# Routing in groups inside the output stage, dispatch with blocks on partitions, first expert weights loaded in dispatch

### Which function is being tuned?

```python
m = concat(rwkv_out, fox_out) @ w_out
x = layer_norm(ALPHA * x + m)                     # the output stage (mix)
scores = sigmoid(x @ router_w)                    # 32 scores per frame
sel = (scores + router_b).reshape(n, 4, 8)
g_idx = argmax(top_k(sel, 2)[0].sum(-1))          # best group by its two best experts
eidx = g_idx * 8 + top_k(sel[g_idx], 2)[1]        # two experts in it
gate = scores[eidx] / scores[eidx].sum()
# frames are sorted by expert into padded blocks; each block has one expert
y = (silu(hb @ w1[e]) * (hb @ w3[e])) @ w2[e]     # per block
x = layer_norm(ALPHA * x + sum of gate * y)       # combine
```

### Which lines change?

Routing is taken out of its own stage and done in `mix` for tiles 0 to 3, 4 to 7, 8 to 11, 12 to 14 and 15 to 16; the tile loop of `mix` is unrolled. In `dispatch` the expert of each half block is computed with half blocks on partitions and turned to one row by a matmul; the frame table is made transposed, in four pieces, and turned back; SyncE loads the first weights inside this stage, so the weight tiles and their semaphores live across both stages.

```diff
@@ mix @@
+        ROUTED = [(0, 4), (4, 8), (8, 12), (12, 15), (15, TILES)]
-            with eng.Fori(0, NT // 2) as j:
-                for slot in (0, 1):
-                    product(2 * j + slot + 1, 1 - slot, j + slot)
-                    tile(2 * j + slot, slot, j)
+            for t in range(NT):
+                product(t + 1, (t + 1) % 2, (t + 1) // 2)
+                tile(t, t % 2, t // 2)
...
+                for n, (lo, hi) in enumerate(ROUTED):
+                    if t == hi + 2:
+                        eng.wait_ge(counted, n + 1)
                 for c in range(KD):
                     mm = eng.matmul(SC[:, 0:EXPERTS], hT[:, c, :], rw[:, c, :], start=(c == 0), stop=(c == KD - 1))
                 mm.then_inc(*pe.done("score"))
+                for n, (lo, hi) in enumerate(ROUTED):
+                    if t == min(hi + 1, NT):
+                        ranks(n, lo, hi)
+
+            def ranks(n, lo, hi):
+                eng.wait_ge(picked, n + 1)
+                eng.wait_ge(*act.after("score", min(hi + 1, NT)))
+                if n:
+                    eng.wait_ge(counted, n)
...
+                        eng.matmul(SC[:, BEFORE + at:BEFORE + at + m], keep["before"][0:rows, :], rhs, start=True, stop=True)
+                        mm = eng.matmul(SC[:, TOTAL + at:TOTAL + at + m], keep["ones"][0:rows, :], rhs, start=True, stop=True)
+                mm.then_inc(ranked, 1)
...
+                for lo, hi in ROUTED:
+                    if t == hi - 1:
+                        eng.wait_ge(*act.after("score", t))
+                        eng.activation(score[:, lo:hi, :], keep["logits"][:, lo:hi, :], ACT.Sigmoid).then_inc(scored, 1)
...
+            def choose(n, lo, hi):
...
+            def count(n, lo, hi):
+                g, m = slice(lo, hi), (hi - lo) * EXPERTS
+                eng.wait_ge(ranked, n + 1)
+                eng.wait_ge(*act.after("score", min(hi + 1, NT)))
+                for t in range(lo, hi):
+                    eng.wait_ge(based, t + 1)
...
+                    eng.tensor_tensor(after_t, base[:, t, :], before_t, ALU.add).then_inc(based, 1)
+                eng.wait_ge(based, hi + 1)
+                eng.tensor_tensor(rank[:, g, :].rearrange("p t e -> p (t e)"), SC[:, BEFORE:BEFORE + m],
+                                  base[:, g, :].rearrange("p t e -> p (t e)"), ALU.add).then_inc(counted, 1)
+                eng.wait_ge(counted, n + 1)
+                for i in (0, 1):
+                    at(eng.tensor_tensor(prod[:, g, i, :], pick[:, g, i, :], rank[:, g, :], ALU.mult))
+                at(eng.tensor_reduce(keep["rank"][:, g, :], prod[:, g, :, :], AX_X, ALU.add))
+
+            def route_behind(t):
+                for n, (lo, hi) in enumerate(ROUTED):
+                    if hi < TILES and t == hi + 1:
+                        count(n, lo, hi)
+                for n, (lo, hi) in enumerate(ROUTED):
+                    if t == min(hi, NT):
+                        choose(n, lo, hi)
+                if t == NT:
+                    count(len(ROUTED) - 1, *ROUTED[-1])
...
                 eng.tensor_tensor(h[:, slot, :], z[:, :], offset[:, :], ALU.add).then_inc(*dve.done("out"))
+                route_behind(t)
@@ dispatch @@
+            at(eng.tensor_tensor(cmp[:, :], end[:, :], col[:, :].broadcast_to([P, EXPERTS]), ALU.is_le))
+            at(eng.tensor_reduce(be_col[:, :], cmp[:, :], AX_X, ALU.add))
+            eng.tensor_scalar(be_col[:, :], be_col[:, :], float(EXPERTS - 1), None, ALU.min).then_inc(ends_known, 1)
             at(eng.tensor_tensor(first[:, :], end[:, :], nb[:, :], ALU.subtract))
+            eng.wait_ge(blocks_turned, 1)
+            at(eng.tensor_copy(be[:, :], blocks_row[0:1, 0:HALF_BLOCKS]))
...
+            for a, b in PIECES:
+                eng.tensor_tensor(in_row[:, a:b, :], count[:, :].unsqueeze(1).broadcast_to([P, b - a, P]),
+                                  partf[:, 1, a:b].unsqueeze(2).broadcast_to([P, b - a, P]), ALU.is_equal).then_inc(marked, 1)
...
+        @block.sync
+        def _(sp):
+            first_row, second_row = expert_loads(sp, io, keep)
+            sp.wait_ge(blocks_known, 1)
+            hold(sp, keep["e_sp_held"])
+            first_row(0, 0, "w1")
+            second_row(0, "w1")
+            first_row(0, 0, "w3")
+            second_row(0, "w3")
+            first_row(1, 1, "w1", "w3")
+            first_row(0, 0, "w2")
...
-                mm = eng.matmul(frames[:, 0:BLOCKS], in_row[0:rows, n, :], in_block[0:rows, n, :],
-                                start=(n == 0), stop=(n == N2 - 1))
+            eng.wait_ge(ends_known, 1)
+            eng.matmul(blocks_row[0:1, 0:P], be_col[:, :], keep["ident"][:, :], start=True, stop=True).then_inc(blocks_turned, 1)
+            for n, (a, b) in enumerate(PIECES):
+                eng.wait_ge(marked, n + 1)
+                for m in range(a, b):
...
+                    mm = eng.matmul(frames[0:BLOCKS, 0:P], in_block[0:rows, m, :], in_row[0:rows, m, :],
+                                    start=(m == 0), stop=(m == N2 - 1))
             mm.then_inc(placed, 1)
+            eng.wait_ge(frames_copied, 1)
+            eng.transpose(frames_back[:, 0:BLOCKS], turned[:, :], keep["ident"][0:BLOCKS, 0:BLOCKS]).then_inc(frames_turned, 1)
```

More of the change, by code:

```diff
@@ L44 @@
 FAR = -1e30
+SECOND = 2
 class Steps:
@@ L2184, in mix @@
         hT = sb("m_hT", [P, KD, P])
+        rb = sb("t_rb", [P, EXPERTS])
+        score, sel, selm, gm, both, rank, base = (sb("t_" + n, [P, TILES, EXPERTS]) for n in (
+            "score", "sel", "selm", "gm", "both", "rank", "base"))
+        top = sb("t_top", [P, TILES, GROUPS, 8])
+        gs, gbest, ebest = (sb("t_" + n, [P, TILES, 8]) for n in ("gs", "gbest", "ebest"))
+        gidx, eidx = sb("t_gidx", [P, TILES, 8], U32), sb("t_eidx", [P, TILES, 8], U32)
+        gid, gsum, ginv = (sb("t_" + n, [P, TILES]) for n in ("gid", "gsum", "ginv"))
+        pick = sb("t_pick", [P, TILES, 2, EXPERTS])
+        prod = sb("t_prod", [P, TILES, 2, EXPERTS])
+        graw = sb("t_graw", [P, TILES, 2])
+        ROUTED = [(0, 4), (4, 8), (8, 12), (12, 15), (15, TILES)]
+        BEFORE, TOTAL = 4 * EXPERTS, 8 * EXPERTS
+        assert all(hi - lo <= 4 for lo, hi in ROUTED)
         weights_loaded = sem("m_weights_loaded")
+        bias_loaded, scored, padded, ranked = sem("t_bias_loaded"), sem("t_scored"), sem("t_padded"), sem("t_ranked")
+        steps, chosen, based, picked, counted = (sem("t_" + n) for n in ("steps", "chosen", "based", "picked", "counted"))
         loaded = [sem(f"m_loaded{s}") for s in (0, 1)]
@@ L2291, in tile @@
                 mm.then_inc(*pe.done("score"))
+                for n, (lo, hi) in enumerate(ROUTED):
[6 more added lines that the diff above has]
+                    eng.wait_ge(counted, n)
+                for rows, a, z in ((P, lo, min(hi, NT)), (NEW, max(lo, NT), hi)):
+                    if a < z:
+                        at, m = (a - lo) * EXPERTS, (z - a) * EXPERTS
+                        rhs = both[0:rows, a:z, :].rearrange("p t e -> p (t e)")
+                        eng.matmul(SC[:, BEFORE + at:BEFORE + at + m], keep["before"][0:rows, :], rhs, start=True, stop=True)
+                        mm = eng.matmul(SC[:, TOTAL + at:TOTAL + at + m], keep["ones"][0:rows, :], rhs, start=True, stop=True)
+                mm.then_inc(ranked, 1)
             eng.wait_ge(keep["w_out_loaded"], 16)
@@ L2315, in tile @@
                 eng.wait_ge(*pe.after("score", t))
-                eng.copy(keep["logits"][:, bass.ds(t, 1), :], SC[:, 0:EXPERTS].unsqueeze(1)).then_inc(*act.done("score"))
+                eng.copy(keep["logits"][:, t, :], SC[:, 0:EXPERTS]).then_inc(*act.done("score"))
+                for lo, hi in ROUTED:
+                    if t == hi - 1:
+                        eng.wait_ge(*act.after("score", t))
+                        eng.activation(score[:, lo:hi, :], keep["logits"][:, lo:hi, :], ACT.Sigmoid).then_inc(scored, 1)
             ahead_over_tiles(eng, product, tile)
@@ L2321, in _, with at, over, row @@
         def _(eng):
+            count_of = [0]
+            def at(ins):
+                count_of[0] += 1
+                ins.then_inc(steps, 1)
+                eng.wait_ge(steps, count_of[0])
+            def choose(n, lo, hi):
+                m = hi - lo
+                def over(ap, rest):
+                    return ap.unsqueeze(2).broadcast_to([P, m, rest])
+                def row(ap):
+                    return ap.unsqueeze(1).broadcast_to([P, m, EXPERTS])
+                def maxima(done, values, best, index):
+                    for t in range(lo, hi):
+                        eng.max(out=best[:, t, :], in_=values[:, t, :]).then_inc(chosen, 1)
+                    eng.wait_ge(chosen, done + m)
+                    for t in range(lo, hi):
+                        eng.max_index(out=index[:, t, :], in_max=best[:, t, :], in_values=values[:, t, :])\
+                           .then_inc(chosen, 1)
```

(163 more changed lines are left out.)

39 lines of the change are left out of this document (8 added, 31 removed).

### What does the profiler show before the change?

How to read it: one execution, slowest core, us unless ns; L and a number is a source line. 1 busy time by engine, 2 the same in 40 slices (tenths; PEclk the granted TensorE clock), 3 DMA queues, 4 the chain that set the end, 5 groups by cost and what they waited for, 6 DMA issues and landing times. The chain is left out here.

```text
span 3971.7 us, 78593 instructions
## 1 busy us (share of the span) xinstructions
PE 3678.5 (93%) x30399; PEld 2207.2 (56%) x30400; DVE 1617.0 (41%) x3477; ACT 985.1 (25%) x1769; POOL 237.6 (6%) x347
## 2 busy tenths in 40 slices
PE   7999997999999999978999979965999999999988
PEld 4444447888888888864555644533333333333333
DVE  1222224666666667566777533343111111111107
ACT  2232222333333333315555421110000000000003
POOL 0000001000000000001111000000000000000005
PEclk9999998999999999989999989976999999999999
DMA  5111111000000000002211342214657666744328
GB/s 211 41 62 49 54 41 34 10 10 18 10 18 10 18 10 18 6 8 100 57 54 54 106 141 84 79 39 181 256 229 296 231 243 266 279 179 174 146 106 308
DMA packets 142952, 420.93 MB, mean 106 GB/s; under 512 B 30408, under 2 KB 73552, under 8 KB 130416
## 3 DMA queue, kind: packets, MB, share of 16 engines
q1 hardware_dynamic: 124176, 349.96, 23.9%
q0 software_dynamic: 11616, 42.21, 3.0%
q10 hardware_dynamic: 6912, 25.17, 1.6%
HBM read 750.60 MB, written 69.36 MB: 206 GB/s over the span
## 5 line engine op out<-in xcount | busy, mean ns | idle before, releaser
L2752 PE MATMUL e_H<-e_w,e_xT 128*64 128x512 f32 x1536 | 687.1, 601 | 18.7 <-DMA e_w<-in_moe_w 15.6
L2753 PE MATMUL e_H<-e_w,e_xT 128*64 x1536 | 686.9, 600 | 0.0
L292 PE MATMUL fp<-f_w,f_xT 128*128 128x512 f32 (+1 forms) x1360 | 533.2, 547 | 9.9 <-DMA f_w<-in_w_in 9.6
L713 PE MATMUL rp_pa<-r_xT,w_rwkv 128*128 128x128 f32 x3808 | 482.6, 281 | 0.7 <-ACT r_xT L1017 0.7
L713 PEld LDWEIGHTS rp_pa<-r_xT,w_rwkv 128*128 128x128 f32 x3808 | 448.4, 192 | 35.3 <-issue 23.0
L2752 PEld LDWEIGHTS e_H<-e_w,e_xT 128*64 128x64 f32 x1536 | 208.2, 138 | 435.3 <-issue 408.8
L292 PEld LDWEIGHTS fp<-f_w,f_xT 128*128 128x128 f32 x1360 | 244.1, 199 | 262.9 <-issue 261.2
L2771 PE MATMUL e_Y<-e_w,e_gT 128*64 128x512 f32 x768 | 339.8, 595 | 1.0 <-DMA e_w<-in_moe_w 1.0
L2772 PE MATMUL e_Y<-e_w,e_gT 128*64 x768 | 339.8, 595 | 0.0
L2771 PEld LDWEIGHTS e_Y<-e_w,e_gT 128*64 128x64 f32 x768 | 101.3, 137 | 197.2 <-issue 189.6
L2753 PEld LDWEIGHTS e_H<-e_w,e_xT 128*64 128x64 f32 x1536 | 208.1, 138 | 0.1
(11 more groups left out here) (414 smaller groups left out, 5279.9 us busy)
## 6 DMA issues: line engine op xcount, KB each, us to landing
e_w<-in_moe_w SPq DMA_DIRECT2D x288, 2048.0 KB
scratch_ypad<-e_y ACTq DMA_DIRECT2D x48, 512.0 KB, 2.7
scratch_h<-m_h SPq DMA_DIRECT2D x17, 512.0 KB, 2.6
z_h<-scratch_h SPq DMA_DIRECT2D x17, 512.0 KB, 5.5
f_x<-in_x_prompt SPq DMA_DIRECT2D x16, 512.0 KB, 3.8
r_x<-in_x_prompt SPq DMA_DIRECT2D x16, 512.0 KB, 3.8
c_v<-in_cache_fox_v SPq DMA_DIRECT2D x4, 2048.0 KB, 11.9
m_x<-in_x_prompt SPq DMA_DIRECT2D x16, 512.0 KB, 4.6
```

The costliest lines, as they stand in the source:

```text
L292: mm = eng.matmul(out, xT[:, slot, k, :], w[:, k, a:a + n], start=(k == 0), stop=(k == KD - 1))
L713: mm = eng.matmul(pre_bank(bank)[:, f * P:(f + 1) * P], w[:, d, (i + f) * P:(i + f + 1) * P], xT[:, d, :], start=(d == 0), stop=(d == KD - 1))
L2752: eng.matmul(out[lower, :], xT[:, s, k, lower], w[:, SECOND, k, :], start=on, stop=off)
L2753: mm = eng.matmul(out[upper, :], xT[:, s, k, upper], w[:, bass.ds(place, 1), k, :], start=on, stop=off)
```

### How long did it take before?

| what | before |
|---|---|
| time, median of 3 runs | 3967.34 us (3963.33 to 3973.94) |
| the profiled execution, its own time | 3973.53 us |
| its span in the profile | 3971.7 us |
| PE busy | 3678.5 us, 93% |
| DVE busy | 1617.0 us, 41% |
| ACT busy | 985.1 us, 25% |
| PE busy from 2652.50 to 2690.00 us | 4.77 of 37.50 us |
| DVE busy from 2652.50 to 2690.00 us | 30.95 of 37.50 us |
| PE busy from 2690.00 to 2722.00 us | 14.90 of 32.00 us, granted clock 0.50 |
| PE busy from 2760.00 to 2900.00 us | 140.00 of 140.00 us, granted clock 1.00 |

### What happened to the run time?

The kernel needs nearly the same time, 0.47% less.

The changed kernel took 3949.53 us (median of 6 runs, 3944.36 to 3953.24) against 3967.01 us for the kernel before in the same runs: 17.5 us less, a ratio of 0.9953 with a 95% interval of 0.9940 to 0.9966. The profiled execution of the changed kernel has a span of 3948.8 us.

The account below looks back on a forecast made before the run. No expert can start while VectorE routes alone and PE then places frames at half clock. Sum: -24.5 + 13 - 0.5 - 4.5 = -16.5, so 3951 us, 8 times in 10 between 3937 and 3964.

Parts of the forecast that it names:

- Routing leaves the path: Between last router scores and dispatch: some 11.5 us of routing remain instead of 36.1, so 24.5 us off the path.
- The output stage pays: Routing inside the output stage makes PE idle and may lower its clock: 13 us in all, net of loop unrolling.
- the named way: In the output stage a group's count waits for PE's rank matmuls, and product f, which PE needs next, stands behind it.
- The split: Output stage cost: idle PE of 3.8 us for each of three groups, 11.4 in all; falling clock can add to it.
- Dispatch hardly shortens: From dispatch start through the gather of first rows: small delays and savings nearly cancel, 0.5 us off in the sum.
- 1 us of delay from the block numbers: In dispatch, block numbers come first and delay the placing of frames by about 1 us.
- 1 for the two turns: In dispatch, the two turns of the frame table add 1 us.
- a little back from the pieces: In dispatch, making the frame table in four pieces gives back a little time; no size given.
- kept them at half clock: PE places frames in dispatch at half clock for 14.90 us before the change; the forecast took no gain from a faster clock.
- meets weight loads that are already running, as before it met those just issued: At the gather of first rows after dispatch: running loads were treated like just issued ones; no gain of its own.
- The forecast's losing case: Output stage stalls cost 24 us in all, gather waits 9 more for 14 MB of weights, half-clock placing 3: about 3979 us.
- The early weights end the wait of the second product: Before the second expert product: early loads remove its 2.22 us wait and slow start, about 4.5 us together.

### Why the prediction came out near, and where it was wrong

The forecast was 3951 us, 16.5 us less; measured were 3949.53, 17.5 us less. The sum came near, but two of its steps were wrong. Together they left out 8.4 us of gain, and about 6 us of loss behind the second expert block, which the forecast did not have either, took most of that back. So the mechanism of the main terms was right, and that the number fits so closely is luck.

Main cause of the measured outcome: two independent parts. Loading the experts' first weights inside dispatch is worth the most: with the loads alone put back into the experts' stage the kernel took 3961.22 us, 11.7 more (10.0 by how far each lies below the kernel before that ran beside it). The new dispatch with these loads, without the new routing, took 3956.34 us against 3967.10. Routing in groups, without the new dispatch, took 3963.55 us against 3968.73, not clear of no change (ratio up to 1.0001): it takes 23.7 us off behind the last router score and puts 13.6 us into the output stage.

- **Routing leaves the path (24.5 us forecast): right.** From the last router scores to the first work of dispatch it went from 36.1 to 13.1 us, 23.0 less. Left there are the fourth group's ranks (1.5 us) and count (1.9), the choice for two tiles (4.8), the ranks and the last count (3.6), and 1.3 until dispatch's numbers are made.
- **The output stage pays (13 us forecast): right, and by the named way.** It grew by 13.7 us. PE waited three times, 9.3 us in all, for the gated product f, since VectorE first waited for the ranks and counted. The split was another one: PE's idle time grew by 8.3 us, where the forecast had 11.4, and its busy time by 5.4 us (12 more matmuls, and a granted clock of 0.92 in place of 0.94). With the count alone moved behind f the stage took 327.3 in place of 339.3 us, and the kernel 3940.68.
- **"Dispatch hardly shortens" (0.5 us with the gather): wrong.** By the forecast's own terms (1 us of delay from the block numbers, 1 for the two turns, a little back from the pieces) dispatch would even have grown, so the 0.5 us taken off rested on no term. From its start to the frame table dispatch went from 31.1 to 25.9 us: the 68 matmuls that place the frames took 9.40 us in place of 14.90, the granted clock rising from 0.50 and averaging 0.82. The forecast kept them at half clock. Placing began 15.9 us into the stage, before 16.0, so the block numbers and the pieces were even, and the turns cost 0.6. But this is not what won time: with these matmuls turned back as they were, placing took 14.90 us at 0.50 again and the kernel 3950.74 us, hardly more than 3949.53.
- **The gather "meets weight loads that are already running, as before it met those just issued", at no gain: wrong.** This is the step that mattered. Running loads are not the same to the gather as loads that have just begun, for most of their bytes are through: 8.27 of 10.49 MB when the gather of the first rows was issued. (The forecast's losing case took 14 MB for these loads; the DMA queue moved 10.49.) The first rows came 10.7 us behind the frame table in place of 14.5, and 15.4 with the loads put back into the experts' stage. A later gather finds the DMA nearly free: with the placing matmuls turned back, and so slow, it was issued when 10.37 MB were through, and the rows came after 6.8 us. Gather, loads and placing are thus one sum, and forecasting them one by one missed 8.4 us (5.1 and 3.8 less than before, where 0.5 was forecast).
- **The early weights end the wait of the second product (4.5 us forecast): right.** From the first expert product to the Silu of the second block 29.6 us became 25.0.
- **What the forecast did not have:** up to that Silu the change wins 23.4 us, 6 more than the time shows. At four later blocks PE waits for weights. In single traces the five kernels measured that route in the output stage lose 25.1 us there on average (21.8 to 28.2), and three traces of kernels that do not lose 18.8 (17.6 to 21.0). This is about what hid most of the 8.4 us of the two wrong steps. Why these waits are longer is open: no run changed anything about them alone.

### What carries over to other kernels?

When work moves from a serial stage into a stage that another engine paces, look for the point at which the two engines wait on each other in turn: here the pacing engine's next input stood behind a count that needed that engine's own result, and changing the order of two pieces on VectorE returned 12 of 13.7 us of stage time. A small gather that everything waits for and a large prefetch share the same DMA engines, so start the prefetch early enough to be through when the gather starts; and before work is put into making the gather's addresses sooner, ask whether the prefetch will then only be in its way for longer. Compare both the stretch that a change touches and the time: here a quarter of the stretch's gain did not arrive.

### What did the runs show of the hardware?

- The 68 matmuls that make the same table ran at a granted clock of 0.50 for all their 14.90 us with 48 columns moving, and rose within it with 128 moving columns and 48-column weights: 9.3 to 10.6 us in four kernels. The mean granted clock was 0.82 in the changed kernel, and 0.73 both with the weight loads put back into the experts' stage and with the count moved behind f. It made no difference whether the DMA was idle (loads put back, 10.55 us) or ran at 429 GB/s beside it (count moved, 10.55 us).
- A scalar function of another kind cost 1.28 us of table load each time, and nothing else in sight: the copy of the last logits ends at 2662.45, the load starts at 2662.46, and the sigmoid starts at 2663.75. The Trainium skill, "ScalarE: Activation LUTs", section "What ACT_TABLE_LOAD costs", gives 1283 ns for the load, which agrees, and a drain of about 1380 ns besides, which does not show here; the measurement decides. It cost the kernel nothing, for VectorE was then still counting the fourth group (until 2665.61).
